# Moving the split weight forms inside their ring slots in a one-core hybrid decoder layer

**Profile.** One profiled execution on the slowest core, in us unless ns is written; L12 is line 12 of the kernel. 1 busy time (PEld: TensorE's weight loads), 2 busy tenths in 40 slices (PEclk: granted clock), 3 DMA queues, 4 the chain that ended last, 5 costly groups with the idle time before them and its releaser, 6 DMA issues.

```text
span 999.8 us, 15937 instructions
## 1 busy us (share of the span) xinstructions
PE 986.0 (99%) x6604; PEld 904.8 (90%) x6604; DVE 753.0 (75%) x942; ACT 513.4 (51%) x721; POOL 17.2 (2%) x28
## 2 busy tenths in 40 slices
PE   9999999999999999999999999999999999999997
PEld 8988889898999998888899998889999999988995
DVE  6979798796999885455675554489988888796756
ACT  6573746757475573223455443366555555552442
POOL 1000000000000000000000000000000000000110
PEclk9999999999999999999999999999999999999999
DMA  8143433415343354135163322213443342262442
GB/s 300 62 140 113 131 123 105 132 59 190 89 123 112 101 167 149 64 125 211 43 209 128 125 87 84 85 39 131 127 127 101 112 127 85 86 210 85 87 104 84
DMA packets 96935, 119.07 MB, mean 119 GB/s; under 512 B 3404, under 2 KB 88032, under 8 KB 96864
## 3 DMA queue, kind: packets, MB, share of 16 engines
q1 hardware_dynamic: 92464, 106.97, 33.1%
q0 software_dynamic: 4256, 11.04, 3.8%
q10 hardware_dynamic: 144, 0.05, 0.0%
HBM read 111.23 MB, written 5.24 MB: 116 GB/s over the span
## 4 chain that ended last, share of the span: by engine, by line
PE 87%; DVE 5%; ACT 4%; issue 2%; DMA 1%; SPq 0%; DVEq 0%; ACTq 0%
PE ps L981 29%; PE ps L983 29%; PE ps L982 29%; PE ps L1010 1%; DVE wl L2239 1%; DMA act<-in_x 1%; DVE o L2427 1%; ACT wh L1616 0%; DVE v L2289 0%; DVE wl L2440 0%; ACT wh L1672 0%; PE ps L1299 0%; ACT gates L1820 0%; ACT L1656 0%; ACT L1646 0%
## 5 line engine op out<-in xcount | busy, mean ns | idle before, releaser
L981 PE MATMUL ps<-xT_h,wh 128*128 128x256 f32 (+1 forms) x512 | 169.8, 332 | 0.8 <-DVE wl L2440 0.5
L982 PE MATMUL ps<-xT_l,wh 128*128 128x256 f32 (+1 forms) x512 | 169.1, 330 | 0.0
L983 PE MATMUL ps<-xT_h,wl 128*128 128x256 f32 (+1 forms) x512 | 169.1, 330 | 0.0
L2440 DVE TENSOR_TENSOR wl<-raw,wh 128x1024 fp32r<-128x1024 f32 x75 | 91.2, 1223 | 57.4 <-ACT wh L1672 57.2
L1672 ACT ACTIVATE wh<-raw 128x1024 fp32r<-128x1024 f32 x75 | 78.5, 1057 | 101.5 <-PE ps L983 67.4
L981 PEld LDWEIGHTS ps<-xT_h,wh 128*128 128x128 f32 x512 | 96.1, 188 | 10.7 <-DVE wl L2440 0.7
L982 PEld LDWEIGHTS ps<-xT_l,wh 128*128 128x128 f32 x512 | 96.6, 189 | 9.3
L983 PEld LDWEIGHTS ps<-xT_h,wl 128*128 128x128 f32 x512 | 96.1, 188 | 9.5
L981 PE MATMUL ps<-xa,wh 128*128 128x256 f32 x368 | 101.9, 277 | 0.4 <-DVE xa L2174 0.4
L983 PE MATMUL ps<-xa,wl 128*128 128x256 f32 x368 | 101.6, 276 | 0.0
L982 PE MATMUL ps<-xa,wh 128*128 128x256 f32 x368 | 101.6, 276 | 0.0
(11 more groups left out here) (350 smaller groups left out, 2622.4 us busy)
## 6 DMA issues: line engine op xcount, KB each, us to landing
raw<-in_w_in SPq DMA_DIRECT2D x42, 512.0 KB, 3.7
raw<-in_ffn_w_gate SPq DMA_DIRECT2D x20, 512.0 KB, 4.0
wx<-in_w_in SPq DMA_DIRECT2D x16, 512.0 KB, 4.8
raw<-in_ffn_w_down SPq DMA_DIRECT2D x7, 1024.0 KB, 5.2
gb<-in_ffn_w_up SPq DMA_DIRECT2D x10, 512.0 KB, 3.9
raw<-in_ffn_w_up SPq DMA_DIRECT2D x10, 512.0 KB, 4.5
raw<-in_lru_w_out SPq DMA_DIRECT2D x8, 512.0 KB, 3.5
raw<-in_sconv_w_out SPq DMA_DIRECT2D x8, 512.0 KB, 3.3
```

The costliest lines, as they stand in the source:

```text
L981: nc.tensor.matmul(dst, st, mv_, start=start, stop=False, skip_group_check=shared)
L982: nc.tensor.matmul(dst, st, mv_lo_part, start=False, stop=False, skip_group_check=shared)
L983: return nc.tensor.matmul(dst, st_lo_part, mv_, start=False, stop=stop, skip_group_check=shared)
L2440: nc.vector.tensor_tensor(w_slot(wl, phase, n).rearrange("p (k n) -> p k n", k=4), src, w_slot(wh, phase, n).rearrange("p (k n) -> p k n", ...
```

**Starting point.**

- median of 3 executions: 1008.17 us
- the three executions: 1001.52, 1008.23, 1008.17 us
- the profiled execution, time / span: 1001.66 / 999.8 us
- granted TensorE clock, mean: 0.997
- busy: PE, PEld: 986.0, 904.8 us
- busy: DVE, ACT, POOL: 753.0, 513.4, 17.2 us
- DMA: 119.07 MB, 119 GB/s

**Reference program.**

```python
def reference(x, mem, ...):
    mix = hybrid_mixer(...)            # z = x @ w_in (1024 x 8192): three causal branches,
                                       # three sigmoid gates, (g0*y0 + g1*y1 + g2*y2) @ w_mix_out
    x = layer_norm(ALPHA * x + mix, ln_g[0], ln_b[0])
    xa = memory_cross_attention(x, mem, w_q, w_k, w_v, w_o)     # 4 heads, 256 memory tokens
    x = layer_norm(ALPHA * x + xa, ln_g[1], ln_b[1])
    ff = (jax.nn.silu(x @ w_gate) * (x @ w_up)) @ w_down        # inner width 2816
    return layer_norm(ALPHA * x + ff, ln_g[2], ln_b[2])
```

**Modification.** In steps whose forms lay at offset 0 they now start further on. The offset is in numbers of 4 bytes: 16 (64 bytes) in all steps of F, 32 (128 bytes) in the gate products of B (not in the branch outputs, `OUT_STEPS`), and in A 0, 16, 32, 0 in the four passes, except for the steps that already had 48. Nothing else differs.

```diff
+        OUT_STEPS = {B0 + 1 + B_SET * (B_SETS - 1) + 4} | set(range(B0 + B_SET * B_SETS + 1, C0))
+
         def w_at(phase, s):
 
             n = FIRST[phase] + s
             if 2 <= n < B0:
-                return 48 if A_ORDER[n % A_BODY][:-1] in ("lru", "pool", "b") else 0
+                if A_ORDER[n % A_BODY][:-1] in ("lru", "pool", "b"):
+                    return 48
+                return 16 * (n // A_BODY % 3)
+            if B0 <= n < C0 and n not in OUT_STEPS:
+                return 32
             if D0 <= n < E0:
                 return (16, 48, 48)[(n - D0) // 2 % 3]
+            if F0 <= n < G0:
+                return 16
             if G0 + G_FIRST <= n < G0 + G_FIRST + G_SET * G_SETS:
                 return 32
             return 0
```

**After the run.** Change in run time: +0.67%.

| | before | after |
|---|---|---|
| median of 18 executions each | 1008.18 us | 1013.70 us |
| lowest, highest | 1000.07, 1011.61 us | 1010.15, 1013.99 us |
| executions below 1005.5 us | 7 | 0 |
| profiled execution, time / span | 1001.66 / 999.8 us | 1010.15 / 1008.3 us |

The change makes the kernel slower: the ratio of after to before is 1.0067, 95% interval 1.0046 to 1.0088. The spread is as telling as the median. Before, 7 of 18 executions lie between 1000.07 and 1003.25 us and 11 between 1008.02 and 1011.61 us, with nothing in between. After, 16 of 18 lie between 1013.42 and 1013.99 us, the other two at 1010.15 and 1010.46 us.

A forecast was written before the change was run, and what follows sets the result against it. TensorE was taken as the bound, so only matmul distance counts: projection 7.5 us, input passes 1.5 us, at most about 8 us either way. With short distances somewhat more frequent, 1004 us was predicted, range 998 to 1012.

The forecast's parts named there:

- The frame: Whole kernel: TensorE busy 986.0 of 999.8 us; no added instruction, byte or wait; only the distance between two matmuls can matter.
- the projection's choice between two paces: Gate and up projection: about 1704 matmuls, 4.4 ns longer each, cost 7.5 us, fitting 6.6 us between old executions; inferred.
- The forecast that it stays within 1%: Whole kernel: time changes by at most 1% either way, chance 0.86; faster by more 0.09, slower by more 0.05.
- somewhat more frequent: 256-column matmuls: new offsets make the short distance come somewhat more often, giving between 1000 and 1008.2 us, likeliest 1004 us.
- the only two paces: 256-column matmuls: the distance between two has two values, 117.7 ns (thirty in 3.53 us) and 113.3 ns (thirty in 3.40 us).
- The offset of a form inside its place in the ring: Both branch gate stretches read forms at offset 0 yet differ, 117.7 and 113.3 ns, so offset alone does not choose.
- 63 products and 1704: Gate and up projection: about 63 x 24 + 192 = 1704 matmuls of 256 columns, worth 7.5 us at the long distance.
- the stop of 0.43 us among the branch gates: Branch gates, after 261.11 us: TensorE's one stop chose the value, 117.7 ns before it and 113.3 ns from 263.86 us.
- The case against: Gates and projection take the long distance every time: 1001.7 + 7.5 + 4.4 = 1013.6 us, still within 1%; no own chance.
- the long one the prediction meant: Projection's matmuls at the long distance, 117.7 ns each, 4.4 ns above the short one, 7.5 us in all.

**Why the prediction was wrong.**

**The main cause.** The kernel is slower because the gate and up projection's 256-column matmuls start 118.7 ns apart, where before they were 113.3 ns apart in some executions and 117.8 ns in others. Which paces are possible goes by a distance of addresses: where the loaded operand (here the weight forms) starts in a partition, less where the streamed one (the token forms) starts, modulo 256 bytes. It was 64 bytes, and the change makes it 128, at which no trace shows either of the faster paces. Moved alone, the projection's forms took the kernel from a median of 1001.57 to 1011.49 us on the same chip, with none of ten executions below 1009.26 us. With everything but this part of the change, the median was 1004.11 us and eight of ten executions were at 1005.41 us or less. With the forms moved in the middle of the projection only, the pace went from 113.3 to 118.6 ns at the first moved form and back at the first one unmoved. In the profiles before and after, the projection's last 1800 matmuls took 204.0 and 213.6 us, which covers the 8.5 us between the executions (0.9 us came back in an input pass, where the profile before had a spell at a lower clock). The pace of 118.7 ns in all of the projection rests on two traces. The times of the 28 executions with this offset (18 of the whole change, ten of its projection part), none below 1009.26 us, only rule out the short pace in the rest.

**What was right.** The frame held: the change adds no instruction and no wait, TensorE bounds everything, and only the time from one 256-column matmul to the next can move. The reading that the spread of the old kernel is the projection's choice between two paces was an inference, and what was measured supports it. With the projection's forms at the old offset and the rest of the change kept, a trace has the long pace there (212.0 us against 204.0 us for the 1800 matmuls, 8.0 us), and the gap between the two groups of old times, 1003.25 to 1008.02 us, fits it. The forecast that it stays within 1% held too.

**The step that failed.** The prediction took the new offsets to make the short pace "somewhat more frequent", and so came to 1004 us, with 1012 us as the upper end. No row supported that direction, and what came was the opposite: at the projection's new offset the short pace is gone, and 118.7 ns stands in its place, 9.6 us more. It also took 113.3 and 117.7 ns for the only two paces. The stretches it read all had the same distance between weights and tokens, 64 bytes modulo 256, in the input passes, the gates, the projection and also in the down projection, where the weights move and the tokens are loaded; so they could not show what another distance does. Working out the addresses from the allocation would have shown that the old layout keeps that one distance everywhere and that the change gives it up. The offset of a form inside its place in the ring, which the prediction compared instead, does not decide it by itself: with weights and tokens both moved by 64 bytes, the projection ran at 117.8 ns in the profile and one execution took 999.81 us.

**Smaller errors.** The projection has 70 products of 24 matmuls and 192 more, 1872, where the prediction reckoned 63 products and 1704. The long pace costs 8.0 us there by the trace, and not 7.5. And the stop of 0.43 us among the branch gates, which the prediction took to have chosen the short pace, chose nothing that paid: in the kernel before the short pace behind it, from 262 to 279 us, was used up in waits, and the gates took 122.0 us in both kernels' profiles.

**The case against, which came true by its number.** The prediction named 1013.6 us for long paces everywhere; the median is 1013.70 us. The terms were others. From the fastest time before, 1000.07 us, the traces give 9.7 us for the whole projection (named: 7.5), 3.1 us for gates that are long from first to last, 125.1 against 122.0 us (named: 4.4), and 0.7 us for the second input pass, 38.7 us at the new distance against 38.0 us where it ran short. That makes 1013.6 us. But no trace of the changed kernel shows such gates; the one execution profiled, 1010.15 us, has mostly short ones. So the number was met partly by luck: the projection's pace behind it was not the long one the prediction meant. The case deserved more than the share the range gave it.

**The mean.** The mean of 18 executions rose from 1006.60 to 1013.34 us, 6.7 us. By an estimate the projection's share is 9.6 us less what it already lost in 11 of 18 executions, 11/18 x 8.0 = 4.9 us: 4.7 us. Up to 0.7 us is the second input pass. The rest would be long gates in more executions: the two after times near 1010 us, one of which was profiled with mostly short gates, against sixteen near 1013.7 us. That the gates' new distance, 192 bytes, makes long gates more frequent is not shown; with the gates' forms moved alone, the ratio was 1.0007 (0.9963 to 1.0051).

**Weight loads and matmuls are not independent here.** The Trainium skill, on the page "TensorE: Matmul & The Clock Gate", section "Step-by-step: what each phase is for", says that TensorE reads SBUF through two independent ports and that loading the next tile's weights takes no read bandwidth from the running matmul. Here the pace of matmuls without a gap changed from 113.3 to 118.6 ns at the very step where nothing but the address of the loaded weights changed, and back; the forms at the new address had been written from 8 us earlier on, without an effect. So what the page states does not cover this case, and the measurement decides: for these fp32r matmuls with a weight load before each, the address that a load reads changes the pace of the matmuls. By what mechanism no run here shows.

The same page, section "Wait — 56ns, not 53.3ns?", gives N / 2.4 GHz plus about 2.5 ns from start to start for back-to-back matmuls of N columns at the full clock, which would be an estimate of 109.2 ns for 256 columns. The traces do not agree: the best steady pace in them is 113.3 ns, at a granted clock of 1.00.

**What to carry to other kernels.**

Where TensorE is full and every matmul has its own weight load, work out the addresses of the loaded and the streamed operand modulo 256 bytes, and treat their distance as a tuning size. Here no trace shows the short pace at 128 bytes; at 64 bytes the projection and the gates had it, at 192 bytes only the gates. Moving a form inside its ring slot adds no instruction. Look at the distance between start times, not at the busy share, which was 99% before and after. And where the times of one kernel fall in groups, compare groups and their shares over many executions: a median of three, 1008.17 us here, was one side of a coin, and the profile, 1001.66 us, the other.

**What the runs showed of the hardware that was not expected.**

- A run of matmuls has steady paces that last for a thousand and more: 113.3, 117.8 and 118.7 ns for 256 columns, all at a granted clock of 1.00. Between loaded and streamed operand, the distances of 64 bytes (projection) and 192 bytes (gates) show the first two both, with the same instructions and operands (in the gates at 192 bytes 532 or 511 matmuls in 60 us).
- At a distance of 128 bytes only 118.7 ns was seen in long runs, in two different phases: the projection, and the second input pass in both profiled kernels that moved it. A product of 24 matmuls between 512-column ones took 120.2 ns a matmul there, against 117.8 ns at 64 bytes.
- The pace follows the address that the weight load reads, at once and without a stop: 113.3 to 118.6 ns at the first form 64 bytes further on, although such forms had been written from 8 us earlier on.
- The pace can change at a stop (0.43 us in the gates of the kernel before) and can stay the same across one (0.42 us at the same place in the kernel after). What decides between the two was not found. It is not only the distance: by their times, the projection was short in 21 of 25 executions before and in 1 of 10 with weights and tokens moved together, on the same chip and at the same distance.
- The same old kernel was below 1005.5 us in 21 of 25 executions on one chip and in 7 of 19 on another.
